# Gate product of a gated attention block: its eight weight units moved into the banded-attention loop, one per head, and its silu moved behind the forgetting heads

### What is the reference?

```python
def attention_mixer(h, w_in, sinks, b_f, w_out, rel_bias):
    proj = h @ w_in
    a_q, a_k, a_v, b_q, b_k, b_v, f_logit, gate = jnp.split(proj, idx, axis=-1)   # gate: 1024 columns
    a_out = swa_sink_attention(a_q, a_k, a_v, sinks, rel_bias)       # 8 heads of 64, banded, window 128
    log_f = jax.nn.log_sigmoid((f_logit + b_f).astype(jnp.float32))
    b_out = forgetting_attention(b_q, b_k, b_v, log_f)               # 8 heads of 64, causal with decay
    y = jnp.concatenate([a_out, b_out], axis=-1) * jax.nn.silu(gate)
    return y @ w_out
```

### What does the change do?

TensorE multiplies one unit of the gate weights in each of the eight steps of the banded attention, between the turned probabilities and the values, into PSUM banks 5 and 6. ScalarE converts one more unit at the start of each step, and after every second unit copies the bank to SBUF (`gate_raw`); VectorE forms the `w_lo` of that unit at the start of its own step. After the forgetting heads the silu is taken from `gate_raw`, and the multiplication and split follow as before. Head outputs and gate rows lie in other tiles than before.

```diff
--- before.py
+++ after.py
@@ -306,6 +306,8 @@
         alibi = [vv[:, (t * 12 + 8) * P:(t * 12 + 8) * P + CAUSAL] for t in range(2)]
         mask = const(C_MASK, CAUSAL)
         ident = const(C_ID, P)
+        gate_raw = [tiles(of, 4, 6), tiles(of, 6, 8), tiles(qz, 0, 2), tiles(qz, 2, 4)]
+        mixed = [tiles(of, 0, 2), tiles(of, 2, 4), tiles(kk, 0, 2), tiles(kk, 2, 4)]
         half = [const(C_COL + 2), const(C_COL + 3)]
         hf = kk[:, 8 * S:12 * S]
         conv = kk[:, 8 * S:12 * S]
@@ -348,7 +350,7 @@
 
         turn_keys = [("moba_in", i) for i in range(12)]
         turn_keys += [("a_kv", 0), ("f", 0)] + [(n, m) for n in ("a_q", "b_q", "b_k", "b_v") for m in range(2)]
-        turn_keys += [("a_gate", m) for m in range(4)] + [("xr", m) for m in range(4)]
+        turn_keys += [("xr", m) for m in range(4)]
         turn_keys += [("l_gate", m) for m in range(4)]
         turn_of = {key: n for n, key in enumerate(turn_keys)}
 
@@ -530,7 +532,23 @@
                     ins = pe.matmul(bank[2][:, 0:S], ones[:, :], tiles(kk, m, m + 1), start=m == 0, stop=m == 7)
                 ins.then_inc(sem("var_done"), 1)
 
-            def attention(kind, scores, value, pair):
+            def gate_unit(i):
+
+                m = i // 2
+                u = unit0("a_gate", 0) + i
+                start_unit(u)
+                if m >= 2 and i % 2 == 0:
+                    pe.wait_ge(sem("gate_read"), m - 1)
+                for k in range(4):
+                    kt = 4 * (i % 2) + k
+                    for f in range(2):
+                        at = k * 256 + f * P
+                        ins = feature_product(bank[5 + m % 2][:, f * S:(f + 1) * S], u, lambda r: r[:, at:at + P],
+                                              tiles(h_hi, kt, kt + 1), tiles(h_lo, kt, kt + 1), kt == 0 and f == 0,
+                                              kt == KT - 1)
+                ins.then_inc(sem("w_used"), 1)
+
+            def attention(kind, scores, value, pair, beside=lambda t: None):
 
                 h0 = HEAD[kind]
                 for t in range(HEADS + 3):
@@ -558,6 +576,8 @@
                                                prob[:, (g % SD) * CAUSAL + i * P:(g % SD) * CAUSAL + (i + 1) * P],
                                                ident)
                         ins.then_inc(sem("prob_turned"), 1)
+                    if t < HEADS:
+                        beside(t)
                     if t >= 3:
                         h = t - 3
                         g = h0 + h
@@ -787,7 +807,7 @@
             pe.wait_ge(sem("akv_spread"), 8)
             attention("swa",
                       lambda h: [(tiles(qz, h // 2, h // 2 + 1), tiles(kk, h // 4 * 2 + h % 2, h // 4 * 2 + h % 2 + 1))],
-                      lambda h, t: vtile(t, h // 4 * 2 + h % 2), True)
+                      lambda h, t: vtile(t, h // 4 * 2 + h % 2), True, gate_unit)
             pe.wait_ge(sem("decay_ready"), 9)
             pe.wait_ge(sem("shifted"), 24)
             pe.wait_ge(sem("probT_ready"), 24)
@@ -797,9 +817,6 @@
                                  (rstd[:, S:2 * S], tiles(bias, h, h + 1))],
                       lambda h, t: vtile(t, 4 + h), True)
             pe.wait_ge(sem("shifted"), 32)
-            for m in range(4):
-                key = ("a_gate", m)
-                end_chunk(columns_chunk(key, turn(key), (h_hi, h_lo)))
             out_projection("attn_o", 9)
             norm_sums(5, False)
 
@@ -893,11 +910,23 @@
                                        bias=pcol["ln_b"][:, 8 * n + m:8 * n + m + 1],
                                        scale=pcol["ln_g"][:, 8 * n + m:8 * n + m + 1]).then_inc(sem("x_ready"), 1)
 
-            def attention(kind, pair, first_unit):
+            def gate_rows(t):
+
+                u = unit0("a_gate", 0) + t
+                if t < HEADS:
+                    ahead(u + AHEAD)
+                if t % 2 == 0 and 0 < t <= HEADS:
+                    act.wait_ge(sem("w_used"), u)
+                    m = t // 2 - 1
+                    act.activation(gate_raw[m], bank[5 + m % 2][:, :], ACT.Copy).then_inc(
+                        sem("gate_read"), 1)
+
+            def attention(kind, pair, first_unit, beside=lambda t: None):
                 h0 = HEAD[kind]
                 ahead(first_unit + AHEAD)
                 sc = SCALE[kind]
                 for t in range(HEADS + 3):
+                    beside(t)
                     if t < HEADS:
                         g = h0 + t
                         p = head_cols(prob, g % SD)
@@ -936,8 +965,7 @@
                                            ACT.Copy).then_inc(sem("o_hi_ready"), 1)
                         elif h % 2:
                             act.wait_ge(sem("head_out"), h0 + h + 1)
-                            n = h // 2 + (4 if kind == "fgt" else 0)
-                            act.activation(tiles(of, n, n + 1), bank[(4, 7)[h // 2 % 2]][:, 0:S],
+                            act.activation(tiles(of if kind == "swa" else kk, h // 2, h // 2 + 1), bank[(4, 7)[h // 2 % 2]][:, 0:S],
                                            ACT.Copy).then_inc(sem("pair_read"), 1)
 
             def ffn(l):
@@ -1100,19 +1128,19 @@
                     for t in range(2):
                         last = act.activation(dst[:, t], src[:, t], ACT.Copy)
                         last.then_inc(sem("turn_read" if o and t else "bv_part"), 1)
-            attention("swa", True, unit0("a_gate", 0))
+            attention("swa", True, unit0("a_gate", 0), gate_rows)
             act.wait_ge(sem("lam_abs"), 1)
             act.activation(small[:, 48:56], small[:, 40:48], ACT.Exp, scale=-1.0).then_inc(
                 sem("lam_exp"), 1)
-            attention("fgt", True, unit0("a_gate", 0))
+            attention("fgt", True, unit0("attn_o", 0))
             for m in range(4):
-                b = turned(("a_gate", m))
                 if m >= 2:
                     act.wait_ge(sem("head_gated"), m - 1)
-                act.activation(prob[:, (m % 2) * 512:(m % 2 + 1) * 512], b[:, :], ACT.Silu).then_inc(
-                    sem("turn_read"), 1)
+                act.wait_ge(sem("gate_read"), m + 1)
+                act.activation(prob[:, (m % 2) * 512:(m % 2 + 1) * 512], gate_raw[m],
+                               ACT.Silu).then_inc(sem("gate_silu"), 1)
                 act.wait_ge(sem("head_gated"), m + 1)
-                act.activation(tiles(o_hi, 2 * m, 2 * m + 2), tiles(of, 2 * m, 2 * m + 2), ACT.Copy).then_inc(
+                act.activation(tiles(o_hi, 2 * m, 2 * m + 2), mixed[m], ACT.Copy).then_inc(
                     sem("o_hi_ready"), 1)
             for m in range(4):
                 product("attn_o", m)
@@ -1314,10 +1342,11 @@
                     if m >= 2 and e is not None:
                         h_low(e, m - 2)
 
-            def attention(kind, pair, first_unit, mod_steps, bias_of):
+            def attention(kind, pair, first_unit, mod_steps, bias_of, beside=lambda t: None):
                 h0 = HEAD[kind]
                 ahead(first_unit + AHEAD)
                 for t in range(HEADS + 4):
+                    beside(t)
                     if t < HEADS:
                         g = h0 + t
                         p = head_cols(prob, g % SD)
@@ -1589,35 +1618,37 @@
             dve.wait_ge(sem("bias_in"), 16 * 8)
             dve.wait_ge(sem("attn_in"), 16 * 3)
             attention("swa", True, unit0("a_gate", 0), (),
-                      lambda t: (tiles(bias, t, t + 1)[:, P:S], tiles(bias, t, t + 1)))
+                      lambda t: (tiles(bias, t, t + 1)[:, P:S], tiles(bias, t, t + 1)),
+                      lambda t: ahead(unit0("a_gate", 0) + t + AHEAD) if t < HEADS else None)
             for h in range(HEADS):
                 dve.tensor_scalar(tiles(bias, h, h + 1), rstd[:, 0:S], const(C_SELF + h), const(C_SEL1 + h),
                                   ALU.mult, ALU.add).then_inc(sem("decay_ready"), 1)
             lam, lab, lex = pcol["lam"], small[:, 40:48], small[:, 48:56]
             magnitude(lab, lam).then_inc(sem("lam_abs"), 1)
-            attention("fgt", True, unit0("a_gate", 0), (2,), causal)
+            attention("fgt", True, unit0("attn_o", 0), (2,), causal)
 
             dve.wait_ge(sem("lam_exp"), 1)
             log1p(small[:, 56:64], lex, (small[:, 64:72], small[:, 72:80]))
             link(dve.tensor_scalar(small[:, 80:88], lam, -1.0, 0.0, ALU.mult, ALU.max))
             link(dve.scalar_tensor_tensor(small[:, 80:88], small[:, 56:64], 2.0, small[:, 80:88], ALU.mult, ALU.add))
             link(dve.tensor_scalar(lam8, small[:, 80:88], -LRU_C, None, ALU.mult))
+            scans = [tiles(kk, 2 * m, 2 * m + 2) for m in range(4)]
+
             def o_low(src, m, count):
                 dve.wait_ge(sem("o_hi_ready"), count + m + 1)
-                dve.tensor_tensor(tiles(o_lo, 2 * m, 2 * m + 2), tiles(src, 2 * m, 2 * m + 2),
+                dve.tensor_tensor(tiles(o_lo, 2 * m, 2 * m + 2), src[m],
```

(11 more changed lines are left out.)

### What does the profiler show before the change?

How to read it: one execution, slowest core, us unless ns; L and a number is a source line. 1 busy time by engine, 2 the same in 40 slices (tenths; PEclk the granted TensorE clock), 3 DMA queues, 4 the chain that set the end, 5 groups by cost and what they waited for, 6 DMA issues and landing times.

```text
span 1042.5 us, 16465 instructions
## 1 busy us (share of the span) xinstructions
PE 883.3 (85%) x6656; PEld 847.1 (81%) x6656; DVE 748.6 (72%) x1173; ACT 515.3 (49%) x871; POOL 72.0 (7%) x110
## 2 busy tenths in 40 slices
PE   0446779899999998997879999999689789988866
PEld 0345669899999988995879999999589668978865
DVE  3828967788786868886767777767688754877663
ACT  0405563744444437447355444443355676455932
POOL 1000010011000000004300010000000000000100
PEclk9877999899999998999999999999999999999977
DMA  8867946287878663996716878675349511624311
GB/s 334 223 131 247 315 130 222 75 291 258 289 256 311 215 226 100 380 335 236 249 74 203 310 256 283 221 264 164 122 132 322 193 41 45 198 62 143 120 41 41
DMA packets 130795, 210.01 MB, mean 201 GB/s; under 512 B 9915, under 2 KB 112039, under 8 KB 123552
## 3 DMA queue, kind: packets, MB, share of 16 engines
q1 hardware_dynamic: 116844, 134.78, 38.4%
q0 software_dynamic: 13216, 73.94, 21.4%
q10 hardware_dynamic: 660, 0.24, 0.1%
HBM read 206.32 MB, written 2.62 MB: 200 GB/s over the span
## 4 chain that ended last, share of the span: by engine, by line
PE 72%; DVE 12%; ACT 8%; DMA 3%; issue 3%; SPq 2%; DVEq 0%; ACTq 0%
PE bank L467 20%; PE bank L468 20%; PE bank L469 20%; PE bank L530 3%; DVE modsum L1220 2%; DMA raw<-in_mod_w 2%; SPq L389 2%; PE bank L518 2%; DVE w_lo L1193 1%; ACT w_hi L857 1%; PE bank L526 1%; DVE rstd L1301 1%; PE bank L473 1%; PE bank L474 1%; PE bank L475 1%
## 5 line engine op out<-in xcount | busy, mean ns | idle before, releaser
L1193 DVE TENSOR_TENSOR w_lo<-raw,w_hi 128x1024 fp32r<-128x1024 f32 (+3 forms) x250 | 292.8, 1205 | 122.0 <-ACT w_hi L857 121.4
L467 PE MATMUL bank<-h_hi,w_hi 128*128 128x256 f32 (+2 forms) x1184 | 342.4, 289 | 27.8 <-DVE h_lo L1273 26.7
L857 ACT ACTIVATE w_hi<-raw 128x1024 fp32r<-128x1024 f32 (+3 forms) x250 | 252.3, 1032 | 199.4 <-PE bank L469 144.5
L468 PE MATMUL bank<-h_lo,w_hi 128*128 128x256 f32 (+2 forms) x1184 | 340.4, 288 | 0.0
L469 PE MATMUL bank<-h_hi,w_lo 128*128 128x256 f32 (+2 forms) x1184 | 340.3, 287 | 0.0
L467 PEld LDWEIGHTS bank<-h_hi,w_hi 128*128 128x128 f32 (+2 forms) x1184 | 231.7, 196 | 30.7 <-issue 30.3
L468 PEld LDWEIGHTS bank<-h_lo,w_hi 128*128 128x128 f32 (+2 forms) x1184 | 231.7, 196 | 0.4 <-issue 0.2
L469 PEld LDWEIGHTS bank<-h_hi,w_lo 128*128 128x128 f32 (+2 forms) x1184 | 231.4, 195 | 0.2
L467 PE MATMUL bank<-o_hi,w_hi 128*128 128x256 f32 x664 | 193.3, 291 | 21.8 <-DVE o_lo L1607 13.0
L468 PE MATMUL bank<-o_lo,w_hi 128*128 128x256 f32 x664 | 191.5, 288 | 0.0
L469 PE MATMUL bank<-o_hi,w_lo 128*128 128x256 f32 x664 | 191.4, 288 | 0.0
(11 more groups left out here) (245 smaller groups left out, 1069.0 us busy)
## 6 DMA issues: line engine op xcount, KB each, us to landing
raw<-in_ffn_w_in SPq DMA_DIRECT2D x44, 1024.0 KB, 7.2
modraw<-in_mod_w POOLq DMA_DIRECT2D x36, 1024.0 KB, 6.7
raw<-in_ffn_w_out SPq DMA_DIRECT2D x22, 1024.0 KB, 8.0
modraw<-in_ada_w POOLq DMA_DIRECT2D x16, 1024.0 KB, 5.4
raw<-in_attn_w_in SPq DMA_DIRECT2D x13, 1024.0 KB, 6.5
raw<-in_moba_w_in SPq DMA_DIRECT2D x12, 1024.0 KB, 8.2
modraw<-in_mod_w POOLq DMA_DIRECT2D x16, 512.0 KB, 4.1
modraw<-in_ada_w POOLq DMA_DIRECT2D x16, 512.0 KB, 4.7
```

Source lines behind the costliest of these rows:

```text
L467: pe.matmul(dst, cut(hi(u)), a_hi, start=first, stop=False, skip_group_check=True)
L468: pe.matmul(dst, cut(hi(u)), a_lo, start=False, stop=False, skip_group_check=True)
L857: act.activation(hi(v), raw_unit(v), ACT.Copy).then_inc(sem("w_hi_ready"), 1)
L1193: dve.tensor_tensor(lo(v), raw_unit(v), hi(v).bitcast(F32), ALU.subtract).then_inc(sem("w_lo_ready"), 1)
```

### How long did it take before?

| | before |
|---|---|
| median time of 3 runs | 1044.78 us (1044.71 to 1045.4) |
| span of the profiled execution | 1042.5 us |
| TensorE (PE) busy over the span | 85% |
| VectorE (DVE) busy | 72% |
| ScalarE (ACT) busy | 49% |
| 820.2 to 846.4 us (banded heads): PE / DVE / ACT busy of 26.20 us | 18.40 / 14.43 / 19.54 us |
| 870.0 to 883.5 us (gate product): PE / DVE / ACT busy of 13.50 us | 13.50 / 5.68 / 7.85 us |

### Did it help?

The edit cost 0.7% of the run time.

| | before | after |
|---|---|---|
| median time | 1045.09 us (4 runs) | 1052.95 us (4 runs) |
| ratio to before | | 1.007 (95% interval 1.0056 to 1.0084) |
| span of the profiled execution | 1042.5 us | 1049.7 us |
| first banded exponential to last copy of its values (starts) | 21.36 us | 43.14 us |
| from there to the last copy of the forgetting heads' values | 24.21 us | 24.49 us |

The kernel became 7.9 us slower. The lower rows are differences of start times in the timelines of ScalarE and VectorE; their sum grows by 7.57 us. Behind that stretch, to the end of the span, it is 144.9 us before and 145.0 us after; ahead of it the span is 0.55 us shorter (first exponential at 823.29 us before, 822.74 after). Together that is the 7.2 us between the two spans, so the loss lies in these three parts.

The account below looks back on a forecast made before the run. Bounds: a VectorE-ScalarE round in the banded attention, TensorE in the gate product. 21.8 + 0.6 + 0.6 + 6.6 - 23.0 = +6.6 us, about +7 with the clock: 1051.8 us, range 1047.0 to 1055.0.

Parts of the forecast that it names:

- pays twice: Two costs against the TensorE time saved: serial banded steps (plus 21.8 us) and a silu chain no longer hidden (6.6 us).
- a serial round: Banded steps from the second on: copy, subtraction, row maxima, exponentials in sequence, 5.6 us a step, banded part plus 21.8 us.
- a last copy of gate rows in the tail: End of the banded part: one last copy of the gate adds 0.6 us.
- the 23.0 us which TensorE saves behind the forgetting heads: Gate product behind the forgetting heads: four chunks of 5.76 us of TensorE time removed, 23.0 us.
- The bare silu chain: Ahead of the output projection: table load 1.28 us, about 1.95 for each of four parts; first chunk ends 6.6 us late.
- a little for the clock: Output projection's first chunk: later still if the clock falls in the gap, taking the sum from +6.6 to about +7 us.
- the unit that is converted ahead of the forgetting heads: Ahead of the forgetting heads: one more weight unit to convert, about 0.6 us.
- The rival: Banded part: conversions overlap with heads, TensorE alone sets the pace, 1044.2 us; chances given: faster 0.06, within 0.2% 0.08.
- its price: The rival's banded part: grows by 23.0 less 7.8 us of TensorE idle time, 15.2 us; sum -0.6 us.
- the pace of the kernel before: Banded attention before the change: no engine full, TensorE busy 18.40 of 26.20 us, a VectorE and ScalarE round sets it.

### Why was the prediction right, and which term was mis-sized?

The prediction was 1051.8 us, a loss of about 7 us; measured were 1052.95 us against 1045.09, a loss of 7.9.

**The main cause: a weight conversion stands ahead of each head's row maxima.** The prediction said that moving the units pays twice, and that first of all each banded step becomes a serial round: ScalarE copies a weight unit, VectorE subtracts, only then takes the row maxima, then ScalarE's exponentials follow; 5.6 us a step, plus 22.4 us with a last copy of gate rows in the tail. The trace shows steps of 5.50 and 5.76 us and a banded part longer by 21.8 us. That eats nearly all of the 23.0 us which TensorE saves behind the forgetting heads. The cause is shown by one move: with VectorE's subtraction placed behind the row maxima, and all work kept, the banded part fell from 43.14 to 33.30 us and the time from 1052.95 to 1041.77 us, below the kernel before. And it is not TensorE's share: with three quarters of the gate's matmuls left out, two steps took the same 11.26 us and the time stayed at 1052.26 us.

**The bare silu chain: right in kind, set too small.** The prediction put 6.6 us on the table load, the four silus, multiplications and splits that nothing hides any more, with "a little for the clock". Measured are 8.5 us: 14.30 us from the last copy of values to VectorE's first read of the projection's first chunk, of which the chunk itself would be 5.78 as before. This is the mis-sized term, and within it the part behind the gap. The projection was to start 5.6 us late, and started 5.76 us after the last copy of values. Then 1.0 us was set for waits between the parts and about 0.4 for the clock; TensorE did not wait there, and the chunk took 2.8 us longer than before (8.57 instead of 5.78). TensorE had stood idle for 5.80 us, and then its matmuls followed each other 0.21 us apart instead of 0.12 for over 5 us; the chunk's stretch has a granted clock of 0.67, a mixture of the two levels, 1.2 and 2.4 GHz. With silu and multiplication left out, the gap was 2 us, the granted clock stayed at 1.00, the chunk took 5.90 us and the time was 1046.01 us. So this cost, too, is nearly as large by itself as the whole loss.

The Trainium skill, "TensorE: Matmul & The Clock Gate", "What's actually happening", says that TensorE's array runs at half its 2.4 GHz once it has been idle and gets the full rate back by being busy. The spacing of 0.21 and 0.12 us agrees with it.

**Small terms.** For the unit that is converted ahead of the forgetting heads the prediction set 0.6 us; the stretch grew by 0.28.

**The rival.** The strongest way to no loss was that conversions overlap with the heads, so that TensorE alone sets the pace: 1044.2 us. The order of VectorE's program did not let them. With the subtraction placed behind the row maxima the rival became real, and the time was 1041.77 us, better than its price: the banded part grew by 11.9 us (21.36 to 33.30), not 15.2. The price took TensorE's 7.8 us of idle time from a window of 26.20 us, where the banded part of 21.36 us has 5.5, and it put all eight gate units into that part, where about seven of 2.88 us fall. And TensorE's own attention work, 15.8 us at a granted clock of 0.92 in the kernel before, came to about 13.1 us at 1.00 in a stream without pauses (33.26 less the seven units). The prediction was also incomplete where it gave the pace of the kernel before to VectorE and ScalarE: 8.0 of the 21.4 us of that chain are TensorE's matmuls.

**What is left.** With both costs taken away the time was 1036.6 us, some 9 us under the kernel before at 1045.83. As an estimate that is the most that the move of the gate product itself is worth, for in that run the work of silu and multiplication is gone altogether; what it would gain with that work kept, but hidden, no run shows. The change lost more than this by where it put two other things.

### What carries over to other kernels?

When work of a full engine is moved into a stretch that is bound by a round through several engines, ask not only whether the engine has room but where each helper instruction lands in the program order of the engines that make the round. Here a subtraction of 1.2 us a step, placed ahead of a head's row maxima, made the banded part 9.8 us longer than the same subtraction placed behind them, where TensorE set the pace. And when a stretch of matmuls goes away, list what ran hidden behind it: here that work surfaced as a gap of 5.8 us, and TensorE paid for the gap a second time with 2.8 us at its lower clock.

The Trainium skill, "Perfetto Trace Analysis", "Optimization Strategy", says that a kernel whose most contended engine changes over time may gain when those stretches are interleaved. Here there was a gain with the late subtraction only: 1041.77 us, against 1052.95 us with the same matmuls in the same place and the subtraction early.

### What did the runs show of the hardware?

- After 5.80 us without a matmul TensorE came back at its lower clock for over 5 us (granted clock 0.67 over the chunk); after 2.05 us without one, with silu and multiplication left out, it kept 1.00.
- One head's attention matmuls took 1.97 us to the end of the last one where TensorE had been idle for 1.02 us ahead of them, and 1.56 us to the start of the next matmul in a stream without pauses. A sum over such ends overstated what a full TensorE needs: 4.85 us a step by the sum, 4.51 measured.
